# Expert tokens exchanged through DRAM slot rows in place of gather and scatter matmuls

**Trace summary.** How to read it: one execution, slowest core, us unless ns; L and a number is a source line. 1 busy time by engine, 2 the same in 40 slices (tenths; PEclk the granted TensorE clock), 3 DMA queues, 4 the chain that set the end, 5 groups by cost and what they waited for, 6 DMA issues and landing times. The chain is left out here.

```text
span 2369.7 us, 30870 instructions
## 1 busy us (share of the span) xinstructions
PE 2145.4 (91%) x11928; PEld 1721.9 (73%) x11928; DVE 1282.0 (54%) x1988; ACT 927.4 (39%) x1436; POOL 23.8 (1%) x42
## 2 busy tenths in 40 slices
PE   6899788899999999658999978899999799999998
PEld 2344357788888757438999755899989578878886
DVE  2235264554355343436774316566566388878885
ACT  2111057333133120405552115544434166767673
POOL 0300000000000000000000000000000000000000
PEclk7899899999999999779999988999999699999999
DMA  9882000233223193004553330245544088878884
GB/s 381 207 268 87 36 37 1 89 107 116 71 100 122 55 364 114 18 36 143 180 208 127 107 129 19 72 165 189 196 137 166 26 305 306 301 287 307 310 309 169
DMA packets 53081, 377.28 MB, mean 159 GB/s; under 512 B 6449, under 2 KB 9521, under 8 KB 11249
## 3 DMA queue, kind: packets, MB, share of 16 engines
q1 hardware_dynamic: 48272, 367.71, 43.4%
q0 software_dynamic: 2624, 6.04, 1.3%
q10 hardware_dynamic: 2080, 2.10, 0.3%
HBM read 370.84 MB, written 4.98 MB: 159 GB/s over the span
## 5 line engine op out<-in xcount | busy, mean ns | idle before, releaser
L1975 DVE TENSOR_TENSOR own_w_low<-ring,own_w_high 128x1024 fp32r<-128x1024 f32 (+1 forms) x240 | 308.8, 1327 | 52.7 <-ACT own_w_high L1907 52.3
L1907 ACT ACTIVATE own_w_high<-ring 128x1024 fp32r<-128x1024 f32 (+1 forms) x240 | 261.3, 1138 | 99.9 <-DMA ring<-in_down 43.5
L2295 PE MATMUL bank<-h_act,ring 128*128 128x256 f32 (+1 forms) x784 | 252.3, 481 | 12.2 <-PEq L2162 4.9
L2295 PEld LDWEIGHTS bank<-h_act,ring 128*128 128x128 f32 x784 | 154.9, 200 | 110.4 <-issue 94.6
L890 PE MATMUL bank<-h_high_ffn,w_high_ffn 128*128 128x256 f32 x704 | 201.4, 286 | 8.2 <-DVE h_low_ffn L429 4.1
L891 PE MATMUL bank<-h_low_ffn,w_high_ffn 128*128 128x256 f32 x704 | 201.1, 286 | 0.0
L892 PE MATMUL bank<-h_high_ffn,w_low_ffn 128*128 128x256 f32 x704 | 200.9, 285 | 0.0
L883 DVE TENSOR_TENSOR w_low_ffn<-ring,w_high_ffn 128x1024 fp32r<-128x1024 f32 (+1 forms) x120 | 159.1, 1328 | 74.0 <-ACT w_high_ffn L880 74.0
L880 ACT ACTIVATE w_high_ffn<-ring 128x1024 fp32r<-128x1024 f32 (+1 forms) x120 | 136.6, 1141 | 139.9 <-PE bank L892 139.9
L589 DVE RECIPROCAL scr<-scr 128x512 f32<-128x512 f32 (+2 forms) x31 | 81.7, 2636 | 170.7 <-ACT scr L567 170.7
L1775 PE MATMUL bank<-own_w_high,own_x_high 128*128 128x512 f32 (+1 forms) x384 | 147.5, 384 | 0.0
(11 more groups left out here) (360 smaller groups left out, 4398.1 us busy)
## 6 DMA issues: line engine op xcount, KB each, us to landing
ring<-in_up SPq DMA_DIRECT2D x132, 1024.0 KB, 4.9
ring<-in_down SPq DMA_DIRECT2D x48, 1408.0 KB, 6.2
work<-in_ada SPq DMA_DIRECT2D x26, 1024.0 KB, 15.0
ada_more<-in_ada SPq DMA_DIRECT2D x22, 1024.0 KB, 12.9
ring<-in_in_e SPq DMA_DIRECT2D x12, 1024.0 KB, 11.3
ring<-in_in_c SPq DMA_DIRECT2D x12, 1024.0 KB, 4.9
ring<-in_up0a SPq DMA_DIRECT2D x11, 1024.0 KB, 4.9
ring<-in_up0b SPq DMA_DIRECT2D x11, 1024.0 KB, 5.0
```

The source lines that it names most:

```text
L1907: act.activation(s.w_high[:, c % BUFFERS, a * w:(a + 1) * w], m.slot(c)[:, a * w:(a + 1) * w], ACT.Copy)\
L1975: dve.tensor_tensor(s.w_low[:, c % BUFFERS, a * w:(a + 1) * w], m.slot(c)[:, a * w:(a + 1) * w], s.w_high[:, c % BUFFERS, a * w:(a + 1) * ...
L2295: last = pe.matmul(bank[:, 0:tokens], w[:, j * P:(j + 1) * P], m.h[:, j, 0:tokens], start=(j == 0), stop=(j == KT - 1))
```

**Old kernel.**

- median of three runs: 2371.07 us (2369.92 to 2378.1)
- the profiled execution: 2371.53 us, span 2369.7 us
- experts, first product to last: 1894.4 to 2352.7 us
- last product to the end: 17.0 us
- mean granted TensorE clock: 0.939
- TensorE busy: 2145.4 us (91%)
- VectorE, ScalarE busy: 1282.0 us, 927.4 us
- read from and written to DRAM: 370.84 MB, 4.98 MB

**Reference program.**

```python
def moe_swiglu(x, w_router, b_router, w_gate, w_up, w_down):
    ...
    logits = (xt @ w_router).astype(jnp.float32) + b_router.astype(jnp.float32)
    top_logit, top_e = lax.top_k(logits, TOP_K)
    top_w = jax.nn.softmax(top_logit, axis=-1)
    ...
    def one_block(args):
        e, toks, w = args
        xb = xt[toks]
        h = jax.nn.silu(xb @ w_gate[e]) * (xb @ w_up[e])
        return (h @ w_down[e]) * w[:, None].astype(h.dtype)

    out = lax.map(one_block, (blk_expert, tok_buf.reshape(n_blk, RB), w_buf.reshape(n_blk, RB)))
    y = jnp.zeros((T, D), x.dtype).at[tok_buf].add(out.reshape(n_rows, D).astype(x.dtype))
    return y.reshape(B, S, D)
```

**Modification.** Two DRAM buffers are added, `in_rows` and `out_rows`, with 256 rows of 1024 numbers for each expert. Both are filled with zeros early, from the first wide feed-forward stage, by two DMAs that ScalarE issues. The routing stage now turns the tokens to rows (transposes that stood at the head of the expert stage before) and computes the row number of each token in its two experts; GpSimd scatters the token rows there with four indirect DMAs. SyncE fetches the 128 rows of the next expert as one DMA and stores the 128 result rows of the expert before as one DMA, in the queue of the weight loads, behind the fourth refill of each expert. TensorE turns the fetched rows with 8 transposes. The result stays in PSUM for no expert; a new last stage fetches each token's two result rows with four indirect DMAs, weights and adds them, turns them back, adds the residual and stores the output in four parts. The matmuls against places and shares, their matrices, and the four banks that summed the results are gone. Loads of the weights and the products with them are as before.

```diff
+        self.in_rows = nc.dram_tensor("in_rows", (NE + 2, TOK, D), F32, kind="Internal")
+        self.out_rows = nc.dram_tensor("out_rows", (NE + 1, TOK, D), F32, kind="Internal")
...
                     if j == 0:
                         for k in range(KT):
                             norm_high(m, act, s, k, TT, offset)
+                    if j == 2:
+                        clear_slots(m, act)
...
+def own_loads(m, s, sp):
+
+    def slot_rows(rows, e):
+        return rows[bass.ds(e, 1), 0:P, :].rearrange("a p d -> p (a d)")
+
+    def exchange(e):
+
+        sp.wait_ge(*m.gathered.at(2 * e + 2))
+        sp.dma_start(s.rows[:, :], slot_rows(m.in_rows.ap(), e + 2)).then_inc(m.rows_landed.sem, 16)
+        sp.wait_ge(*m.out_copied.at(2 * e + 2))
+        sp.dma_start(slot_rows(m.out_rows.ap(), e), s.out).then_inc(m.out_rows_stored.sem, 16)
+
+    sp.wait_ge(*m.rows_scattered.at(64))
+    sp.dma_start(s.rows[:, :], m.in_rows.ap()[1, 0:P, :]).then_inc(m.rows_landed.sem, 16)
+    sp.dma_start(m.out_rows.ap()[0, 0:P, 0:TOK], m.c("zero")).then_inc(m.out_rows_stored.sem, 16)
+    with sp.Fori(0, NE - 1) as e:
+        for k in range(CHUNKS):
+            refill_expert(m, sp, e, k)
+            if k == 3:
+                exchange(e)
+    for k in range(CHUNKS - RING):
+        refill_expert(m, sp, NE - 1, k)
+        if k == 3:
+            exchange(NE - 1)
+    sp.wait_ge(*m.out_copied.at(2 * NE + 2))
+    sp.dma_start(m.out_rows.ap()[NE, 0:P, :], s.out).then_inc(m.out_rows_stored.sem, 16)
+    sp.wait_ge(*m.out_rows_stored.at(16 * NE + 32))
 
 
...
-        self.tokens = sb("tokens", [P, 2, D], F32)
+        self.rows = sb("rows", [P, D], F32)
         self.silu, self.prod = sb("silu", [P, 2, TOK], F32), sb("prod", [P, 2, TOK], F32)
         self.out = m.h[:, :, TOK:TOK + P]
-        rest = m.bias[:, NE * TOK + 512:]
-        self.place = rest[:, 0:256].rearrange("p (t c) -> p t c", t=2)
-        self.shared = rest[:, 256:512].rearrange("p (t c) -> p t c", t=2)
...
 def own_tensor(m, s, pe):
 
 
-    def gather(c):
+    def turn_rows(c):
 
         for i in range(4):
-            k = 4 * c + i
-            for t in range(2):
-                last = pe.matmul(s.side(512)[:, i * P:(i + 1) * P], s.tokens[:, t, k * P:(k + 1) * P],
-                                 s.place[:, t, :], start=(t == 0), stop=(t == 1))
+            last = pe.transpose(m.bank[4 + c][:, i * P:(i + 1) * P], s.rows[:, (4 * c + i) * P:(4 * c + i + 1) * P],
+                                m.c("ident"))
         last.then_inc(m.gathered.sem, 1)
 
     def product(out, high, low, c, at, n, start, stop):
     def turn(e, g):
 
         pe.wait_ge(*m.swiglu_ready.at(e * GROUPS + (g + 1)))
-        if g == 0:
-            pe.wait_ge(*m.back_copied.at(e + 1))
-        else:
+        if g:
             pe.wait_ge(*m.hidden_ready.at(e * GROUPS + g))
         for i in range(group_tiles(g)):
             last = pe.transpose(s.side(512)[:, i * P:(i + 1) * P], s.prod[:, g % 2, i * P:(i + 1) * P], m.c("ident"))
         last.then_inc(m.hidden_turned.sem, 1)
 
-    def scatter():
-
-        for k in range(KT):
-            last = pe.matmul(total(m, k), s.out[:, k, :], s.back, start=False, stop=False)
-        return last
-
-    for b in range(4):
-        for i in range(4):
-            last = pe.transpose(m.bank[b][:, i * P:(i + 1) * P],
-                                m.h[:, b % 2 * 4 + i, b // 2 * P:(b // 2 + 1) * P], m.c("ident"))
-        last.then_inc(m.tokens_turned.sem, 1)
-    for b in range(4, 8):
-        pe.matmul(m.bank[b][:, :], m.c("ident"), m.zeros, start=True, stop=False)
-    pe.wait_ge(*m.tokens_copied.at(2))
-    pe.wait_ge(*m.tokens_moved.at(2))
     for d in range(2):
         last = pe.matmul(s.result(GROUPS + d)[:, :], m.c("ident"), m.zeros, start=True, stop=True)
     last.then_inc(m.tokens_turned.sem, 1)
-    pe.wait_ge(*m.place_ready.at(1))
-    gather(0)
-    pe.wait_ge(*m.acts_low.at(1))
-    gather(1)
-    pe.wait_ge(*m.acts_low.at(2))
-    pe.matmul(s.side(256), m.c("ident"), m.zeros[:, 0:256], start=True, stop=True).then_inc(m.shared_turned.sem, 1)
+    pe.wait_ge(*m.rows_landed.at(16))
+    turn_rows(0)
+    turn_rows(1)
 
     with pe.Fori(0, NE) as e:
         for g in range(GROUPS):
                 last.then_inc(m.unit_done.sem, 1)
             if g >= 1:
                 turn(e, g - 1)
-            if g == 2:
-                scatter()
         for d in range(2):
             pe.wait_ge(*m.swiglu_ready.at(e * GROUPS + (GROUPS - 2 + d)))
             if d == 1:
-                pe.wait_ge(*m.place_ready.at(e + 2))
-                gather(0)
+                pe.wait_ge(*m.rows_landed.at(16 * e + 32))
+                turn_rows(0)
+                turn_rows(1)
             for c in (11 + 2 * d, 12 + 2 * d):
-                if c == 14:
-                    pe.wait_ge(*m.acts_low.at(2 * e + 3))
-                    gather(1)
                 pe.wait_ge(*m.weights_low.at(e * HALVES + 2 * (c + 1)))
                 if d == 0:
                     pe.wait_ge(*m.hidden_ready.at(e * GROUPS + (3 if c == 11 else GROUPS)))
                     last = product(s.result(GROUPS + d)[:, col:col + n], s.y_high[:, j, :], s.y_low[:, j, :], c, at, n,
                                    j == 0, j == ET - 1)
                 last.then_inc(m.unit_done.sem, 1)
-        pe.wait_ge(*m.shared_ready.at(e + 1))
-        pe.wait_ge(*m.acts_low.at(2 * e + 4))
-        for t in range(2):
-            last = pe.transpose(s.side(256)[:, t * P:(t + 1) * P], s.shared[:, t, :], m.c("ident"))
-        last.then_inc(m.shared_turned.sem, 1)
-    pe.wait_ge(*m.out_copied.at(2 * NE + 2))
-    pe.wait_ge(*m.back_copied.at(NE + 1))
-    scatter()
-    for b in range(4, 8):
-        last = pe.matmul(m.bank[b][:, :], m.c("ident"), m.zeros, start=False, stop=True)
-    last.then_inc(m.down_ready.sem, 1)
 
...
     def tokens_high(n, c):
 
         act.wait_ge(*m.gathered.at(n + 1))
-        act.activation(s.x_high[:, 4 * c:4 * c + 4, :], s.side(512).rearrange("p (a t) -> p a t", a=4), ACT.Copy)\
+        act.activation(s.x_high[:, 4 * c:4 * c + 4, :], m.bank[4 + c][:, :].rearrange("p (a t) -> p a t", a=4), ACT.Copy)\
            .then_inc(m.acts_high.sem, 1)
 
     def take_out(d):
         n = P * group_tiles(g)
         act.activation(s.silu[:, g % 2, 0:n], s.result(g)[:, 0:n], ACT.Silu).then_inc(m.silu_ready.sem, 1)
 
-    def take_back(n):
-        act.wait_ge(*m.shared_turned.at(n + 1))
-        act.activation(s.back, s.side(256), ACT.Copy).then_inc(m.back_copied.sem, 1)
-
-    for b in range(2, 4):
-        act.wait_ge(*m.tokens_turned.at(b + 1))
-        act.activation(s.tokens[:, b // 2, b % 2 * 512:(b % 2 + 1) * 512], m.bank[b][:, :], ACT.Copy)\
-           .then_inc(m.tokens_copied.sem, 1)
-    act.wait_ge(*m.tokens_turned.at(5))
+    act.wait_ge(*m.tokens_turned.at(1))
     with act.Fori(0, NE) as e:
         for c in range(CHUNKS):
             act.wait_ge(*m.unit_done.at(e * CHUNKS + (c - BUFFERS + 1)))
             if c == 0:
+                act.wait_ge(*m.out_rows_stored.at(16 * e + 16))
                 take_out(0)
                 tokens_high(2 * e, 0)
             if c == 1:
                 tokens_high(2 * e + 1, 1)
             if c == 2:
                 take_out(1)
-                take_back(e)
...
+def clear_slots(m, act):
+
+    for rows in (m.in_rows, m.out_rows):
+        flat = rows.ap().rearrange("e r d -> (e r d)").rearrange("(p n w) -> p n w", p=P, w=TOK)
+        act.dma_start(flat, m.c("zero").unsqueeze(1).to_broadcast(list(flat.shape))).then_inc(m.slots_cleared.sem, 16)
+
+
+def combine_stage(m):
+
+
+    nc = m.nc
+    rows = m.scr[:, 0:4 * D].rearrange("p (t j d) -> p t j d", t=2, j=2)
+    flat = m.out_rows.ap().rearrange("e r d -> (e r) d")
+    with nc.Block(no_gpsimd_drain=True) as block:
+
+        @block.gpsimd
+        def _(pool):
+            for t in range(2):
+                for j in range(2):
+                    pool.indirect_dma_start(rows[:, t, j, :], None, flat,
+                                            bass.IndirectOffsetOnAxis(ap=m.slots[:, 2 * j + t:2 * j + t + 1], axis=0))\
+                        .then_inc(m.out_rows_landed[t].sem, 16)
+
+        @block.scalar
+        def _(act):
+            for t in range(2):
+                act.wait_ge(*m.out_rows_landed[t].at(32))
+                act.activation(rows[:, t, 0, :], rows[:, t, 0, :], ACT.Copy, scale=m.choice[:, t:t + 1])\
+                   .then_inc(m.rows_weighted.sem, 1)
+
+        @block.vector
+        def _(dve):
+            for t in range(2):
+                dve.wait_ge(*m.rows_weighted.at(t + 1))
+                dve.scalar_tensor_tensor(out=rows[:, t, 0, :], in0=rows[:, t, 1, :], scalar=m.choice[:, 2 + t:3 + t],
+                                         in1=rows[:, t, 0, :], op0=ALU.mult, op1=ALU.add).then_inc(m.rows_summed.sem, 1)
+            for b in range(4):
+                x = m.x[:, 2 * b:2 * b + 2, 0:TOK]
```

(128 more changed lines are left out.)

**After the run.** New time over old: 1.0055, so slower.

The changed kernel takes 2382.51 us (median of 12 runs, 2378.84 to 2392.45) against 2371.4 us before on the same chip (12 runs, 2365.92 to 2378.22). The ratio is 1.0055, with a 95% interval of 1.0042 to 1.0067: slower by half a per cent. The profiled execution took 2383.47 us, its span is 2381.7 us against 2369.7 us, and its mean granted TensorE clock is 0.927 against 0.939.

The account below looks back on a forecast made before the run. TensorE and the DMA weight stream were taken as close limits, with the weights binding the changed experts' stage. Terms 16 + 2 - 8 gave 10 us gained: 2361 us, range 2332 to 2398 us.

Parts of the forecast that it names:

- the 10 that were forecast: Whole kernel: net gain of 10 us, from 16 in the experts, 2 at the head, less 8 at the end.
- its term: Experts' stage: 55 us an expert in place of 57, so 2 us gained on each, 16 us in all.
- the zeros come at no cost: First wide feed-forward stage: writing 20 MB of zeros takes mostly idle DMA engines some 67 us, adding nothing to the time.
- a held ScalarE as the strongest way to a slower kernel: Where zeros are issued: ScalarE is held, TensorE starves, its clock falls, 2400 us; chance of any slower result 0.29.
- the zeros would delay the weight chunks: Alternative in the slower case: zeros and rows delay the weights, TensorE starves, 2400 us; slower overall given 0.29.
- TensorE is spared 48 us: Experts' stage: gathers and scatter go, 8 transposes come; 6 us an expert, 48 us in all if nothing else binds.
- the weight stream takes most of it back: Experts' stage: 18.35 MB an expert at about 335 GB/s takes 55 us; 32 us lost to the weight stream.
- a clock of 0.94 in one stretch: Experts' stage: TensorE clock noted in the stretch whose chain holds a 7.8 us wait for a down chunk; no separate term.
- The head and the tail: Before the first expert product, 2 us gained; after the last, 25 us in place of 17, so 8 us lost.

**Why the prediction was wrong.**

The main cause of the slowdown is the writing of 20 MB of zeros, in the manner in which it is issued. Two DMAs of 10 MB and 9 MB follow each other directly on ScalarE's queue in the first wide feed-forward stage. The first issue took 0.66 us, the second held ScalarE for 28.7 us, TensorE ran out of weight parts and stood for 17 us, its granted clock fell to 0.50 and was full again some 4 us after it resumed, and the stage grew from 300.5 to 319.3 us. With those two issues alone added to the kernel before, it became slower by 16 us (ratio 1.0065, interval 1.0044 to 1.0085). With the second issue put some 65 us later and nothing else changed, that issue took 0.55 us, the stage 300.6 us, and the whole changed kernel was faster than before: 2360.36 against 2368.68 us, ratio 0.9965, interval 0.9952 to 0.9978. That these 8 us of gain lie near the 10 that were forecast is in part luck: the experts' stage gave less than its term and the stretch ahead of it more.

Point by point:

- **The step that failed: the zeros come at no cost.** They cost 18.8 us in the stage that issues them. The prediction counted the time of the DMA engines (67 us forecast, about 57 us measured by the share of the queue), found them mostly idle in that stage, and stopped there. It did not count the issuing engine. That engine was ScalarE, and every weight of that stage passes through it. The prediction did name a held ScalarE as the strongest way to a slower kernel, but only as the bad case, and priced it at 2400 us where the kernel came to 2382.5. The trace before could not price it: its largest DMA was of 2 MB.
- **That the zeros would delay the weight chunks, which the prediction named beside it, did not happen.** With the two issues put apart, the DMA engines were at a share of 1.04 while TensorE was busy for 20 of 20 us at full clock, and no engine waited for a chunk there.
- **The bottleneck of the experts' stage was named rightly, and its term mis-sized.** The prediction said that TensorE is spared 48 us and that the weight stream takes most of it back, 16 us remaining; 8.9 remained (458.3 to 449.4 us). The 48 us are right: at full clock, TensorE's busy time in the stage was 436.7 us with the old code and 388.4 us with the new. With half of each weight chunk loaded, and all the matmuls and the exchange kept, the stage fell to 410.2 us, so TensorE and the engines beside it could follow. With the exchange of rows left out it took 423.9 us. So by these runs, of 48 us 8.9 were kept, 25.5 went to the 1 MB of rows that each expert now moves, and 13.7 to the weights. The forecast used 335 GB/s; the whole experts' stretches held 328, at which the 18.35 MB of an expert take 55.9 us in place of 55, some 7 us over eight experts. A stage time is that of one trace: the old code took 458.3 and 453.4 us in two, the new 449.4 and 446.5, so what was kept lies between 4 and 12 us.
- **How the weight stream took it back: by idle time and by the clock.** TensorE's idle time in the stage rose from 18.5 to 44.5 us. And its mean granted clock was 0.96 where it had been 0.99, so the same 1880 matmuls kept it busy for 404.9 us where they took 388.4 us with half chunks at full clock. The 16 us between them are as much as the forecast left as gain; the prediction noted a clock of 0.94 in one stretch, and gave the clock no term in its sum.
- **The rows cost together what their bytes say, but unevenly.** 0.5 MB at 328 GB/s is 1.6 us, so 3.2 us an expert for both, and leaving out both saved 3.2. Leaving out the store alone saved 2.4 us, leaving out the fetch as well only 0.8 more. Storing in pieces of 4 KB in place of 512 bytes changed the stage by 0.9 us, so piece length is not the reason. Why the first half megabyte taken away, the store, gave more than the second is open. The Trainium skill, in "DMA: Bandwidth & Descriptors", section Specifications, puts the least piece for full rate at 512 bytes; by that rule the two stores should cost the same, and the runs agree (448.5 and 449.4 us).
- **The head and the tail came out in the direction argued.** The stretch from the router's stage to the first product gained 5.1 us where 2 were forecast, and the tail grew by 7.5 us where 8 were.

On the held issue, the time shown for a DMA instruction is worth a second look. It took 0.66 us for 10 MB that landed 34.2 us later, and 28.68 us for 9 MB that landed 68.5 us later, so it is not the time of the transfer. The Trainium skill says the same in "Perfetto Trace Analysis", section DMA Instruction — HWDGE (DVE, Sync): the profiled time covers taking the descriptor generator, generating the descriptors and passing on the semaphore, not the movement of data. The second held ScalarE until 508.5 us, 4.8 us before the first had landed (513.3 us), and with the first long landed it took 0.55 us. That a buffer of descriptors was full would explain this; it is an inference from these times, and no run shows how much such a buffer holds.

**What to carry to other kernels.**

When a change adds a large transfer, price it twice: on the DMA engines, and on the engine that issues it. Two large DMAs back to back on the queue of an engine that has work to do can stop that engine for tens of microseconds; put them where it is idle, or wide apart, and then full DMA engines beside it did no harm here. When matmuls are traded for traffic in a stage where DMA and TensorE are both nearly full, first try the stage with half the bytes: it tells how much of what TensorE is spared can be kept at all. And compare a stage of unchanged code in two traces before a difference of a few microseconds is read as an effect: here it came to 3 and 5 us.

**What the runs showed of the hardware that was not expected.**

- One issue on ScalarE's queue of 10,240 pieces of 1 KB returned after 0.66 us; a second of 9,216 pieces right behind it held the engine for 28.4 to 28.9 us in each of six kernels that had the pair; 65 us later it took 0.55 us.
- 128 rows of eight 512-byte pieces and 128 rows of one 4 KB piece stored 0.5 MB at the same cost to the stage (449.4 and 448.5 us).
- Issue of the longer pieces took SyncE 0.36 us in place of 0.58 us a store, and the stage did not get shorter by more than 0.9 us.
- An indirect DMA of 128 rows of 4 KB held GpSimd for 0.95 to 1.1 us, and the last of four landed 5.8 us after its issue in the tail.
